# Rotation angles of the state-space steps formed on TensorE instead of GpSimd

### Which function is being tuned?

```python
a_bar = jnp.exp(lam * dt)
b_bar = ((a_bar - 1.0) / lam)[..., None] * lax.complex(b_re, b_im)
bu = jnp.einsum('blgh,gph->blgp', ug, b_bar)
_, states = lax.associative_scan(_ssm_combine, (a_seq, bu), axis=1)
y = jnp.einsum('blgp,ghp->blgh', states, c).real.reshape(bsz, length, D_MODEL)
y = y + d_skip * u
y = jax.nn.gelu(y)
```

### Which lines change?

In steps 2 to 7 the angles come from PE. The ratio's high and low parts are stored per step side by side, transposed once on PE in the first step and copied to SBUF by ScalarE. A constant table of chunk numbers is loaded from memory. Per step PE multiplies the transposed ratios by the table (`angle_sums`, into `round_ps`); VectorE rounds that into `whole`; PE sums `whole`, the high and the low products (`angle_parts`, into `exact_ps`); VectorE clamps. GpSimd's `angles` runs for steps 0 and 1 alone, and GpSimd weighs `s_b` ahead of `inputs` instead of after the output tables.

```diff
+def angle_columns():
+    c = np.zeros((2, QP, 3, QP, NC), np.float32)
+    for g in range(QP):
+        c[:, g, 0, g] = 1 - np.arange(NC)
+        c[0, g, 1, g] = c[1, g, 2, g] = np.arange(NC) - 1
+    return c.reshape(2 * QP, 3, QP * NC)
...
             sp.dma_start(xs[:], d["xs5"]).then_inc(S["x_landed"], 16)
+            sp.dma_start(chunks[0:2 * QP, :, :], d["s5_chunks"]).then_inc(S["cx_landed"], 16)
...
 # GpSimd
             def step(e, p, use):
-                inputs(e + 1)
-                angles(e + 1, 1 - p)
-                states_out(e, p)
                 if e + 2 < NQ:
                     weigh(e + 2)
+                inputs(e + 1)
+                states_out(e, p)
...
 # ScalarE, first step
+                act.wait_ge(S["ang_exact"], 1)
+                act.activation(t8T[0:2 * QP, 0:4, :], ps[0:2 * QP, YT_BANK, :].rearrange("p (e n) -> p e n", n=P), ACT.Copy)
+                act.activation(t8T[0:2 * QP, 4:6, :], ps[0:2 * QP, Y_BANK, 0:2 * P].rearrange("p (e n) -> p e n", n=P), ACT.Copy)\
+                    .then_inc(S["std"], 1)
                 angles(e + 1, 1 - p)
...
 # VectorE, matrices(e, p)
+                on_pe = e >= 2
                 dve.wait_ge(S["ang_ready"], e + 1)
-                dve.tensor_scalar(turns, ang_sum[:], ROUND, -ROUND, ALU.add, ALU.add)
+                if on_pe:
+                    dve.tensor_scalar(whole[:], round_ps, ROUND, -ROUND, ALU.add, ALU.add).then_inc(S["ang_rounded"], 1)
+                else:
+                    dve.tensor_scalar(turns, ang_sum[:], ROUND, -ROUND, ALU.add, ALU.add)
                 dve.wait_ge(S["convps"], e + 1)
+                if on_pe:
+                    dve.wait_ge(S["u_ready"], e)
...
-                dve.tensor_tensor(turns, ang[:], turns, ALU.subtract)
+                if not on_pe:
+                    dve.tensor_tensor(turns, ang[:], turns, ALU.subtract)
...
-                dve.tensor_tensor(turns, turns, ang_lo[:], ALU.add)
+                if not on_pe:
+                    dve.tensor_tensor(turns, turns, ang_lo[:], ALU.add)
                 dve.tensor_tensor(winT[:], winT[:], wtmp[:], ALU.add).then_inc(S["winT_ready"], 1)
-                dve.drain()
-                dve.tensor_scalar(ang[:], turns, 0.5, -0.5, ALU.min, ALU.max).then_inc(S["ang_reduced"], 1)
+                if on_pe:
+                    dve.wait_ge(S["ang_exact"], e)
+                    dve.tensor_scalar(ang[:].rearrange("p g c -> p (g c)"), exact_ps, 0.5, -0.5, ALU.min, ALU.max)\
+                        .then_inc(S["ang_reduced"], 1)
+                else:
+                    dve.drain()
+                    dve.tensor_scalar(ang[:], turns, 0.5, -0.5, ALU.min, ALU.max).then_inc(S["ang_reduced"], 1)
...
 # PE
+            def transposed_ratio():
+                pe.wait_ge(S["turn"], 3)
+                for e in range(2, NQ):
+                    bank = YT_BANK if e < 6 else Y_BANK
+                    last = pe.transpose(ps[0:2 * QP, bank, (e - 2) % 4 * P:((e - 2) % 4 + 1) * P],
+                                        t8[:, e * 2 * QP:(e + 1) * 2 * QP], ident)
+                last.then_inc(S["ang_exact"], 1)
+
+            def angle_sums(e):
+                pe.wait_ge(S["ang_reduced"], e)
+                pe.matmul(round_ps, t8T[0:2 * QP, e - 2, :], chunks[0:2 * QP, 0, :], start=True, stop=True)\
+                    .then_inc(S["ang_ready"], 1)
+
+            def angle_parts(e):
+                pe.wait_ge(S["ang_rounded"], e - 1)
+                pe.matmul(exact_ps, ident, whole[:], start=True, stop=False)
+                pe.matmul(exact_ps, t8T[0:2 * QP, e - 2, :], chunks[0:2 * QP, 1, :], start=False, stop=False)
+                pe.matmul(exact_ps, t8T[0:2 * QP, e - 2, :], chunks[0:2 * QP, 2, :], start=False, stop=True)\
+                    .then_inc(S["ang_exact"], 1)
...
             def begin(e, p, use):
                 matrices(e)
                 inputs(e, p)
+                transposed_ratio()
                 for _ in range(6):
-                    pe.matmul(ps[:, Y_BANK, :], ident, cst[:, 0:T], start=True, stop=True)
+                    pe.matmul(ps[:, PT_BANK[0], :], ident, cst[:, 0:T], start=True, stop=True)
...
             def step(e, p, use):
+                angle_parts(e + 1)
                 turn_outputs(e - 1)
                 matrices(e + 1)
-                outputs(e, p, use, between=lambda: inputs(e + 1, 1 - p))
+                def between():
+                    inputs(e + 1, 1 - p)
+                    if e + 2 < NQ:
+                        angle_sums(e + 2)
+                outputs(e, p, use, between=between)
```

More of the change, by code:

```diff
@@ L286, in build @@
         conv = s5buf("s5_conv", [QG, GH])
+        chunks = s5buf("s5_chunks", [3, QP * NC])
+        t8T = s5buf("s5_t8T", [NQ - 2, P])
+        whole = s5buf("s5_whole", [QP * NC])
         dI = s5buf("s5_dI", [G, GH])
@@ L295, in build @@
         S = {n: sem("s5_" + n) for n in (
-            "par_landed", "bc_landed", "x_landed", "dt", "turn", "wave", "ratio", "xsq", "sumsq", "sumps",
+            "par_landed", "bc_landed", "x_landed", "dt", "turn", "wave", "ang_rounded", "ang_exact", "xsq", "sumsq", "sumps",
             "std", "prologue", "zeroed", "ang_ready", "ang_reduced", "half_ready", "decay_ready", "rot_done", "u_ready", "u_copied",
             "wout_ready", "winT_ready", "psT_ready", "psT_free", "convps", "conv_copied", "conv_ready", "w_ready",
-            "s_ready", "y_done", "y_evac", "yT_begun", "yT_ready", "gelu_ready", "yhi_ready", "ylo_ready", "cx_landed")}
+            "s_ready", "y_done", "y_evac", "yT_ready", "gelu_ready", "yhi_ready", "ylo_ready", "cx_landed")}
         toep_landed = [sem(f"s5_toep_landed{n}") for n in range(2)]
@@ L344, in half_of @@
             return slice(NC * (g // 4), NC * (g // 4) + NC)
-        t8_hi, t8_lo = small[:, 13, :], small[:, 14, :]
+        t8 = small[:, 13:15, :].rearrange("p n g -> p (n g)")
+        t8_hi, t8_lo = (t8.rearrange("p (e r g) -> p e r g", r=2, g=QP)[:, :, r, :] for r in range(2))
+        round_ps, exact_ps = (ps[:, ANG_BANK, n * QP * NC:(n + 1) * QP * NC] for n in range(2))
         b_raw = [braw[:, n, :].rearrange("p (g h) -> p g h", h=GH) for n in range(2)]
@@ L358, in angles @@
             def angles(e, p):
-                gs = bass.ds(e * QP, QP)
                 pool.wait_ge(S["half_ready"], e + 1)
-                pool.tensor_tensor(ang2[p][:], bc(t8_hi[:, gs], 2, NC), bc(const("chunk"), 1, QP), ALU.mult)
-                pool.tensor_tensor(ang_lo2[p][:], bc(t8_lo[:, gs], 2, NC), bc(const("chunk"), 1, QP), ALU.mult)
+                pool.tensor_tensor(ang2[p][:], bc(t8_hi[:, e, :], 2, NC), bc(const("chunk"), 1, QP), ALU.mult)
+                pool.tensor_tensor(ang_lo2[p][:], bc(t8_lo[:, e, :], 2, NC), bc(const("chunk"), 1, QP), ALU.mult)
                 pool.drain()
@@ L385, in skips @@
                 pool.wait_ge(S["par_landed"], 16)
-                pool.wait_ge(S["cx_landed"], 16 * 2)
+                pool.wait_ge(S["cx_landed"], 16 * 3)
                 pool.tensor_tensor(dskip[0:GH, :], dskip[0:GH, :], gain5[0:GH, :], ALU.mult)
@@ L397, in begin @@
             def begin(e, p, use):
-                pool.wait_ge(S["ratio"], 1)
+                pool.wait_ge(S["turn"], 3)
                 angles(e, p)
@@ L404, in begin @@
                 inputs(e)
+                weigh(e + 2)
                 inputs(e + 1)
                 states_out(e, p)
-                weigh(e + 2)
             def step(e, p, use):
-                inputs(e + 1)
-                angles(e + 1, 1 - p)
-                states_out(e, p)
                 if e + 2 < NQ:
                     weigh(e + 2)
+                inputs(e + 1)
+                states_out(e, p)
             def finish(e, p, use):
@@ L442, in s5_scalar @@
                 act.activation(xsq[:, g:g + QG, :], xs[:, g:g + QG, :], ACT.Square).then_inc(S["xsq"], 1)
-            act.wait_ge(S["turn"], 3)
+            act.wait_ge(S["turn"], 4)
             act.activation(pw_ren[:], pw_re[:], ACT.Copy, scale=-1.0)
             act.activation(pw_imn[:], pw_im[:], ACT.Copy, scale=-1.0)
-            act.wait_ge(S["cx_landed"], 16 * 2)
+            act.wait_ge(S["cx_landed"], 16 * 3)
             act.wait_ge(S["zeroed"], 2)
@@ L563, in s5_vector @@
             dve.drain()
-            dve.tensor_scalar(t8_hi, turn[:, CH, :], ROUND / 4096, -ROUND / 4096, ALU.add, ALU.add)
+            t8_of = turn[:, CH, :].rearrange("p (e g) -> p e g", g=QP)
+            dve.tensor_scalar(t8_hi, t8_of, ROUND / 4096, -ROUND / 4096, ALU.add, ALU.add)
             dve.drain()
-            dve.tensor_tensor(t8_lo, turn[:, CH, :], t8_hi, ALU.subtract).then_inc(S["ratio"], 1)
+            dve.tensor_tensor(t8_lo, t8_of, t8_hi, ALU.subtract).then_inc(S["turn"], 1)
             a1, den, t0, t1, qr, qi, t2, t3 = (small[:, n, :] for n in range(5, 13))
@@ L797, in turn_outputs @@
                 pe.wait_ge(S["gelu_ready"], e + 1)
-                pe.sem_inc(S["yT_begun"], 1)
```

(20 more changed lines are left out.)

### Where does the old version spend its time?

How to read it: one execution, slowest core, us unless ns; L and a number is a source line. 1 busy time by engine, 2 the same in 40 slices (tenths; PEclk the granted TensorE clock), 3 DMA queues, 4 the chain that set the end, 5 groups by cost and what they waited for, 6 DMA issues and landing times.

```text
span 1958.7 us, 26446 instructions
## 1 busy us (share of the span) xinstructions
PE 1885.5 (96%) x9556; PEld 1527.4 (78%) x9556; DVE 777.9 (40%) x1398; ACT 808.4 (41%) x1181; POOL 868.4 (44%) x431
## 2 busy tenths in 40 slices
PE   5889999999999999999999999999998999999997
PEld 3778788888887786578888888877885878888886
DVE  7962232222016999815222200455566052222103
ACT  4653344443125434825343421446336154444211
POOL 6844354444434242944444444434333434434441
PEclk9999999999999999999999999999998999999998
DMA  2043233333322232022323233322310223322331
GB/s 106 24 148 97 71 119 95 97 96 98 98 95 87 65 97 75 1 67 88 103 86 107 90 103 96 105 85 92 123 65 1 97 77 106 96 96 90 103 96 43
DMA packets 51816, 170.77 MB, mean 87 GB/s; under 512 B 6688, under 2 KB 11552, under 8 KB 51232
## 3 DMA queue, kind: packets, MB, share of 16 engines
q1 hardware_dynamic: 50304, 164.96, 26.6%
q10 hardware_dynamic: 1440, 4.83, 0.6%
HBM read 165.32 MB, written 2.10 MB: 85 GB/s over the span
## 4 chain that ended last, share of the span: by engine, by line
PE 88%; DVE 7%; DVEq 2%; ACT 1%; DMA 1%; issue 1%; SPq 0%; ACTq 0%
PE ps L229 24%; PE ps L231 24%; PE ps L230 23%; PE ps L1483 3%; PE ps L1485 3%; PE ps L1484 3%; PE ps L1206 2%; PE ps L1220 1%; PE ps L1228 1%; DVE h_lo L1129 1%; DVE xT L1052 1%; DMA s_gains<-in_s_gain 1%; PE ps L1522 1%; DVEq L651 1%; DVEq L648 0%
## 5 line engine op out<-in xcount | busy, mean ns | idle before, releaser
L219 POOL TENSOR_TENSOR w_lo<-raw,w_hi 128x1024 fp32r<-128x1024 f32 x296 | 713.1, 2417 | 984.0 <-ACT w_hi L212 984.0
L229 PE MATMUL ps<-h_hi,w_hi 128*128 128x512 f32 (+1 forms) x1456 | 570.9, 392 | 3.8 <-DVE h_lo L1129 2.4
L231 PE MATMUL ps<-h_hi,w_lo 128*128 128x512 f32 (+1 forms) x1456 | 567.4, 390 | 0.0
L230 PE MATMUL ps<-h_lo,w_hi 128*128 128x512 f32 (+1 forms) x1456 | 567.3, 390 | 0.0
L212 ACT ACTIVATE w_hi<-raw 128x1024 fp32r<-128x1024 f32 x296 | 311.4, 1057 | 499.6 <-PE ps L231 449.2
L229 PEld LDWEIGHTS ps<-h_hi,w_hi 128*128 128x128 f32 (+1 forms) x1456 | 272.6, 187 | 63.1 <-issue 6.4
L231 PEld LDWEIGHTS ps<-h_hi,w_lo 128*128 128x128 f32 (+1 forms) x1456 | 272.6, 187 | 58.7
L230 PEld LDWEIGHTS ps<-h_lo,w_hi 128*128 128x128 f32 (+1 forms) x1456 | 272.6, 187 | 58.0 <-issue 0.5
L229 PE MATMUL ps<-hid_hi,w_hi 128*128 (+1 forms) x528 | 205.4, 389 | 0.0
L230 PE MATMUL ps<-hid_lo,w_hi 128*128 (+1 forms) x528 | 205.4, 389 | 0.0
L231 PE MATMUL ps<-hid_hi,w_lo 128*128 (+1 forms) x528 | 205.4, 389 | 0.0
(11 more groups left out here) (364 smaller groups left out, 2098.6 us busy)
## 6 DMA issues: line engine op xcount, KB each, us to landing
raw<-in_w_gu SPq DMA_DIRECT2D x132, 512.0 KB, 3.5
raw<-in_w_down SPq DMA_DIRECT2D x66, 512.0 KB, 3.5
raw<-in_w_mix SPq DMA_DIRECT2D x33, 512.0 KB, 3.4
raw<-in_w_dsa SPq DMA_DIRECT2D x29, 512.0 KB, 3.5
raw<-in_w_glu SPq DMA_DIRECT2D x16, 512.0 KB, 3.9
raw<-in_w_out SPq DMA_DIRECT2D x12, 512.0 KB, 3.5
raw<-in_w_o SPq DMA_DIRECT2D x8, 512.0 KB, 3.5
s_x<-in_xs SPq DMA_DIRECT2D x1, 2048.0 KB, 11.6
```

What stands on the lines that cost most here:

```text
L219: pool.tensor_tensor(w_lo[slot][:], raw[slot][:], w_hi[slot][:].bitcast(F32), ALU.subtract)\
L229: pe.matmul(o, wh, ah, start=start, stop=False)
L230: pe.matmul(o, wh, al, start=False, stop=False)
L231: return pe.matmul(o, wl, ah, start=False, stop=stop)
```

### What were the times without the change?

| | |
|---|---|
| time, median of 3 (range) | 1961.37 us (1960.65 to 1965.03) |
| the profiled execution: time, span | 1960.54 us, 1958.7 us |
| PE busy over the span | 1885.5 us (96%) |
| VectorE busy, 24 to 116 us | 82.7 of 92 us |
| PE busy, 24 to 116 us | 73.8 of 92 us |
| granted PE clock in 24-50, 50-72, 72-94, 94-116 us | 0.93, 0.84, 1.00, 1.00 |
| large projections begin | at 137.5 us |

### What happened to the run time?

About level: a run takes 0.23% less time than it did.

The changed kernel took 1956.55 us in the median of eight runs (1953.48 to 1959.62), the kernel before 1961.66 us in the runs beside it (1959.95 to 1965.03): a ratio of 0.9977, 95% interval 0.9969 to 0.9986, about 5 us less. The ratio is worked out from all runs and need not equal that of the two medians; its interval is a gain of 2.7 to 6.1 us.

A forecast was written before the change was run, and what follows sets the result against it. The prediction took VectorE, then the new loop through PE, to bound the state-space steps. The loop's 3 to 4 us plus 1 us for GpSimd's relief gave about 4.6 us less: 1956.8 us, within 1953.0 to 1960.5.

The forecast's parts named there:

- VectorE sets the pace: In the eight state-space steps VectorE limits the loop; one pass took 12.21 us, state products waiting 1.37 us for its `s_zout`.
- Two instructions of 0.35 us off VectorE: In six of eight steps VectorE loses L645 and L649, counted 0.35 us apiece, 0.7 us per step, if VectorE remains the limit.
- One microsecond for GpSimd's relief: State-space steps: with three GpSimd instructions fewer, GpSimd and VectorE slow one another less, adding 1 us of gain.
- The new loop through PE, 11.72 us: Per step: state products 3.81 us, three new products 1.5 us, clamp and recurrence 6.41 us; 0.5 us under today's pass.
- the loop's own gain: In six state-space steps the new limit allows 0.5 to 0.7 us per step, 3 to 4 us in all.
- The slower end: PE idles between steps, its clock falls, the clamp waits 1.5 us longer in six steps; near 1966 us; chance of slower 0.08.
- The prologue is hidden: Before the steps: the transposes, two ScalarE copies and the extra load should fall into idle time; no size given.

### Why was the prediction right in direction and size, and wrong in its parts?

**Main cause.** The step loop is paced by VectorE, and the change made it faster by taking work from VectorE and from GpSimd at once; neither alone does much. With VectorE's subtraction and addition left out of the kernel before, six passes of the loop fell from 76.78 to 75.45 us; with GpSimd's three angle instructions left out, also to 75.45; with both left out, to 69.73. So 1.3, 1.3 and 7.1 us. The changed kernel's six passes take 72.71 us, 3.0 more than with both left out. Of these, 2.1 us are the round trip through PE, which holds five passes at 11.86 us instead of 11.43. The other 0.85 us lie in the first pass, in which VectorE waits for PE nowhere: there `s_conv` takes 1.23 us instead of 0.27 beside GpSimd's output table, which comes later than in the run without the products. GpSimd's new order, `s_b` weighed ahead of the tables, stands in both the diff and that trace, but its price was not tested by itself. That leaves 4.1 us in the stage; the whole kernel took 1956.55 us against 1961.66.

**VectorE sets the pace: right.** With both parts gone and no new product on PE, five passes take 11.43 or 11.44 us each and VectorE waits for another engine once between 44 and 118 us, 0.5 us.

**Two instructions of 0.35 us off VectorE, 0.7 us per step, 4 us in six: right only where GpSimd's are gone too.** Each takes 0.34 us from its start to the next instruction's. Left out alone they gave 1.3 us, 1.07 of it in the last of the six passes, which has no angle instruction of GpSimd beside it: 11.43 instead of 12.50 us, 0.68 for the two and 0.40 because the last `winT` instruction now started ahead of GpSimd's output table. In the other five passes VectorE's large instructions stood back to back with GpSimd's, took turns with them, and grew from 1.22 to 1.48 us and more, which ate nearly all of the gain.

**One microsecond for GpSimd's relief: the term that was mis-sized.** Putting the three GpSimd instructions back into the changed kernel cost 2.6 us of the six passes (72.71 to 75.27). Without the new products on PE, and with VectorE already short, taking them away was worth 5.7 us (75.45 to 69.73). The row that the term rested on showed the same sum on GpSimd at 0.72 to 1.60 us; I saw the collision in it but priced it apart from VectorE's instructions, though the one decides when the other collides.

**The new loop through PE, 11.72 us: right, a little short.** The prediction added state products, three new products, and clamp to the next state products. The pass measured 11.86 us in five of six: the three products took 1.75 us, not 1.5, 0.58 us each where half of a filler product of twice the columns is 0.5, and the first of them starts 3.64 us after the state products, not 3.81. The clamp waits 0.5 us for them in each; with one product instead of three the pass fell to 11.40 us. The prediction did not weigh PE's whole work as a rival limit, and it came close: PE is busy 11.82 us in four of these passes. It is the loop that binds: in the last turn, where PE has one product fewer and waits 0.66 us for `s_zout`, the length is 11.86 us as well. But a shorter round trip with the same work on PE would, by these figures, have gained next to nothing.

**The sum came out near by luck: its errors cancel.** I took 12.21 us as today's pass, the shortest of the six (they ran from 12.21 to 13.17, 12.80 in the mean), so the loop's own gain over that pass was 0.35 us and not 0.5 to 0.7; the rest came out of the longer passes, whose length was collisions. Undisturbed, VectorE's pass with the two instructions would take 12.11 us (11.43 plus 0.68), an estimate; the six passes before lie 4.1 us above that. In the changed kernel the excess over 11.43 us that is no wait for PE is 2.0 us, all in the first pass. So by this estimate the stage gained 4.1 us by VectorE's shorter stream and 2.1 by fewer collisions and waits, and lost 2.1 to the round trip. My 3 to 4 us for the loop plus 1 us for relief, 4.6, met the measured 5.1 us, but with the shares misplaced.

**The slower end did not come.** The fear was that PE would idle, fall to its lower clock and make the clamp wait longer. In the changed kernel PE is busy 72.5 of the 74 us between 44 and 118 us and its granted clock was 1.00, above the 0.95 of before. The danger was real all the same: where VectorE was made later again by a subtraction and an addition with both operands in SBUF, PE idled 0.8 us, the granted clock was 0.72 in one stretch of 12 us, and the kernel took 1970.30 against 1962.35 us. Idling does not account for the clock by itself: from 106 to 130 us of that trace PE was busy only 20 of 24 us at a granted clock of 1.00.

**The prologue is hidden: right as far as the first `s_zout`.** It came at 43.83 us against 43.57, and between 43.45 and 43.80 in the other traces.

The Trainium skill says in "SBUF — State Buffer", section "Who interferes with whom", that a VectorE instruction with two inputs in SBUF contends with a GpSimd instruction that reads SBUF, while one with at most one input in SBUF, outside the two-port modes, does not contend. The traces agree: the subtraction with one operand in PSUM took 0.43 us in all eight steps of the kernel before, also where it ran beside a GpSimd product, and an addition of the same size with both in SBUF took 1.17 us beside GpSimd's tables and 0.42 us alone.

### What carries over to other kernels?

Where two engines collide, the length of an instruction is no constant that can be taken off: leave out each part alone and both together before you say which one paid. Read a loop's pass over all its turns, not from its shortest one, and ask what the longer turns were made of. When work moves to an engine with free time, look for the new round trip: here three short products between VectorE's rounding and its clamp made a loop of 11.86 us where VectorE alone needs 11.43. Count that engine's whole work as well: PE was then busy 11.82 of the 11.86 us, so that a shorter round trip alone would hardly have paid.

### What did the runs show that was not expected?

Removing instructions from the busiest engine can lengthen its remaining ones: 1.22 became 1.48 us when two instructions of 0.43 us between them were left out. By the rows they had been the gaps in which GpSimd got its turn. A product with 8 rows took about as long as one with 128 (0.69 and 0.70 us for 256 columns): the depth of these small products bought no time. And a start 0.1 us earlier or 0.6 us later than GpSimd's output tables decided whether a `winT` instruction took 1.23 or 1.63 us. The collisions are not confined to `winT`: `s_conv`, 0.27 us undisturbed, took 0.48 to 0.91 us in three passes of the kernel before and 1.23 us in the first pass of the changed one.
